# RWKV-7 layer on eight cores: the chunk ahead of a core's own tokens worked out for its last 32 tokens

### What is the reference?

```python
# one layer: x is (1, 2048, 1024) float32; 16 heads of 64
y = rms_norm(x, norm_g[0])
# RWKV-7 time mixing: per head a 64x64 state, one step per token
_, y = lax.scan(rwkv7_step, zeros, (r, decay, k, v, -kk, kk * a))
mean = jnp.mean(y, axis=-1, keepdims=True)
var = jnp.var(y, axis=-1, keepdims=True)
y = ((y - mean) * lax.rsqrt(var + RWKV_GN_EPS)).reshape(B, S, D) * ln_w + ln_b
bonus = jnp.sum(r_h * k_h * r_k, axis=-1, keepdims=True) * v_h
y = ((y + bonus.reshape(B, S, D)) * g) @ w_o
h = x + rms_norm(y, norm_g[1])
...
# conv_ffn(rms_norm(h, norm_g[2])): the convolution looks back two tokens
gate, up = jnp.split(x @ w_in, 2, axis=-1)
gate = sum(conv_w[FFN_CONV - 1 - s] * shift_right(gate, s) for s in range(FFN_CONV)) + conv_b
y = (silu(gate) * up) @ w_out
h = h + rms_norm(y, norm_g[3])
```

### What does the change do?

In chunk 13, every output step of the recurrence runs on columns 96 to 127 only. Chunk 15 no longer makes the state that would follow it (`tok` and `zn` are left out). In `finish_tokens` the split high/low product of chunk 13 with w_o is replaced by plain float32 products of its last 32 tokens. Each of four column tiles of 32 gives a quarter of the 1024 columns, so that token r, quarter j stands in partition 32j + r of one bank. Row sums over the four quarters are one product with a 0/1 matrix; norm, residual and turn are done on 128 x 256, and only two tokens are kept of it. Loads, buffers and the order on VectorE and ScalarE follow.

```diff
+AHEAD = 32
+FOLD = P // AHEAD
...
 def recur(...)
+    cols = lambda i: slice(C - AHEAD, C) if i == FIRST else slice(0, C)
+    def gather_fills(i):
+        return [("k", "dve")] + ([("tok", "act")] if i < NI - 1 else []) + [("rhs", "act")]
     def solve_fills(i):
-        f = [..., ("d1", "dve"), ("zn", "dve")]
+        f = [..., ("d1", "dve")] + ([("zn", "dve")] if i < NI - 1 else [])
...
-   attend(g, i, name, SB if name == "rb" else SK, owns[i - FIRST][:, :, SR:SR + C])
+   attend(g, i, name, SB if name == "rb" else SK, owns[i - FIRST][:, :, SR:SR + C], cols(i))
...
-   V.reciprocal(yn[g][:, half, :], yn[g][:, half, :]).then_inc(yn_ready[g], 1)
+   V.reciprocal(yn[g][:, half, cols(i)], yn[g][:, half, cols(i)]).then_inc(yn_ready[g], 1)
...   # cols(i) likewise in the matmuls and copies of Y, centred, var, in rb, rk, and in the gating
-   wait_taken(pe, g, i, "tok")
+   wait_taken(pe, g, i, "tok" if i < NI - 1 else "k")
...
 def finish_tokens(...)
-        pO = [bank[0:2], bank[2:4], bank[0:2]]; pT = bank[4:6]
+        pO = [bank[0:2], bank[2:4]]; pT = bank[4:6]; pA = bank[6]
...   # sync
-                for n in range(OC):
-                    sp.dma_start(h[n][:, :], x_rows[FIRST + n, :, :]).then_inc(x_loaded[n], 16)
+                for n in range(NB):
+                    sp.dma_start(h[n][:, :], x_rows[FIRST + 1 + n, :, :]).then_inc(x_loaded[n], 16)
+                for j in range(FOLD):
+                    group, of = slice(AHEAD * j, AHEAD * (j + 1)), slice(W4 * j, W4 * (j + 1))
+                    sp.dma_start(ahead_post[group, :], a["norm_g"][0, 1:2, of].to_broadcast([AHEAD, W4])).then_inc(ahead_loaded, 16)
+                    sp.dma_start(ahead_h[group, :], x_rows[FIRST, C - AHEAD:C, of]).then_inc(ahead_loaded, 16)
...   # tensor
                 def project(n):
                     pe.wait_ge(g_lo, CREDIT + n + 1)
-                    pe.wait_ge(scaled, CREDIT + HALVES * (n - 1))
-                    pe.wait_ge(squared, CREDIT + HALVES * (n - 1))
                     for q in range(KC):
                         if n == 0:
                             pe.wait_ge(wo_lo, q + 1)
-                        if n == OC - 1 and q == 3:
+                        if n == 1 and q in (2, 6):
+                            sum_ahead(q // 4)
+                        if n == 1 and q == KC - 1:
                             turn(0)
-                        if n == OC - 1 and q == KC - 1:
-                            turn(1)
+                            turn_ahead()
...
+                        if n == 0:
+                            project_ahead(q)
+                def project_ahead(q):
+                    for j in range(FOLD):
+                        mm = T_.matmul(pA[AHEAD * j:AHEAD * (j + 1), 0:W4], gated[0][:, q, C - AHEAD:C],
+                                       wo_raw[q][:, W4 * j:W4 * (j + 1)], start=(q == 0), stop=(q == KC - 1))
+                    mm.then_inc(ahead_made, 1)
+                def sum_ahead(n):
...
+                    T_.matmul(pA_sums[n], same_row, ahead_ss[n], start=True, stop=True).then_inc(ahead_summed, 1)
+                def turn_ahead():
+                    pe.wait_ge(ahead_hn_ready, 1)
+                    for c in range(W4 // P):
+                        mm = T_.transpose(bank[6][:, W4 + P * c:W4 + P * (c + 1)], ahead_hn[:, P * c:P * (c + 1)], k.ident[:, :])
...
                 keep_busy(28)
                 project(0)
+                ...   # the turn of conv_rows, before after project(1)
                 project(1)
-                project(2)
                 keep_busy(48)
-                turn(2)
+                turn(1)
...   # vector, after the low halves of w_o
+                low_g(1)
                 dve.wait_ge(post_loaded, 32)
                 dve.wait_ge(small_loaded, 48)
...
-                low_g(1)
                 weigh(0, 0)
                 add_rows(0)
-                low_g(2)
+                add_ahead()
+                low_w(0)
                 normalise(0)
-                ...
-                weigh(1, 0)
-                add_rows(1)
-                normalise(1)
+                normalise_ahead()
                 turned(0)
-                low_w(0)
-                low_y2(0)
-                turned(1)
-                weigh(2, 0)
-                add_rows(2)
-                low_y2(1)
-                normalise(2)
-                turned(2)
-                low_y2(2)
+                turned_ahead()
+                weigh(1, 0)
+                add_rows(1)
+                low_y2(0)
+                low_ahead()
+                normalise(1)
+                turned(1)
+                low_y2(1)
```

More of the change, by code:

```diff
@@ L1728, in recur @@
     order = {INV: [(i, name, e) for i in range(NI) for name, e in Inverse.fills()],
-             SOL: [(0, name, e) for name, e in gather_fills]}
+             SOL: [(0, name, e) for name, e in gather_fills(0)]}
     for i in range(NI):
@@ L1732, in recur @@
         if i + 1 < NI:
-            order[SOL] += [(i + 1, name, e) for name, e in gather_fills]
+            order[SOL] += [(i + 1, name, e) for name, e in gather_fills(i + 1)]
     chain_of, nth_fill, taker, nth_took = {}, {}, {}, {}
@@ L1890, in gate_half @@
                     pool.wait_ge(yn_ready[g], CREDIT + 2 * n + half + 1)
-                    G.tensor_tensor(gated[n][:, pairs, :], gated[n][:, pairs, :], yn[g][:, part, :], ALU.mult)\
+                    G.tensor_tensor(gated[n][:, pairs, cols(i)], gated[n][:, pairs, cols(i)], yn[g][:, part, cols(i)], ALU.mult)\
                      .then_inc(gated_ready[g], 1)
                     pool.wait_ge(gated_ready[g], CREDIT + 2 * n + half + 1)
-                    G.tensor_tensor(gated[n][:, pairs, :], gated[n][:, pairs, :], owns[n][:, pairs, SBV:SBV + C], ALU.add)\
+                    G.tensor_tensor(gated[n][:, pairs, cols(i)], gated[n][:, pairs, cols(i)],
+                                    owns[n][:, pairs, SBV:SBV + C][:, :, cols(i)], ALU.add)\
                      .then_inc(yg_ready[g], 1)
@@ L2047, in do @@
                             dve.wait_ge(cleared, NG + 2)
[L2048 to L2049 removed]
+                        of = slice(0, C) if name == "k" else cols(i)
+                        V.copy_predicated(dst[:, :, :].rearrange("p (a e) t -> p e a t", e=2)[:, :, :, of],
+                                          (before_all if name == "k" else upto_all)[:, :, :, of], both(b)[:, :, :, of])\
                          .then_inc(took["dve"][SOL][g], 1)
@@ L2077, in solve_step, with attend @@
                     mm.then_inc(filled[SOL][g], 1)
-                def attend(g, i, name, at, moving):
-                    Inverse.attend(nc, banks[g][SOL], rows[i % 2][:, g * GP:(g + 1) * GP, at:at + C], moving[:, g * GP:(g + 1) * GP, :])\
+                def attend(g, i, name, at, moving, of=slice(0, C)):
+                    Inverse.attend(nc, banks[g][SOL], rows[i % 2][:, g * GP:(g + 1) * GP, at:at + C],
+                                   moving[:, g * GP:(g + 1) * GP, :], of)\
                      .then_inc(filled[SOL][g], 1)
@@ L2179, in do @@
                                     left = U[g][:, p, part] if of == "U" else vals[i % 2][:, g * GP + p, part]
-                                    mm = T.matmul(out[part, p, :], left, att[g][:, 2 * p + h, :], start=False, stop=last,
+                                    mm = T.matmul(out[part, p, :], left, att[g][:, 2 * p + h, cols(i)], start=False, stop=last,
                                                   skip_group_check=True)
@@ L2254, in finish_tokens @@
         split = lambda s, x, part: w[:, x, KC // 2 * s + part, :]
+        W4 = D // FOLD
         post1 = sb("post_attention", [P, D]); post2 = sb("post_ffn", [P, D])
         g = [sb(f"g_split{s}", [P, 2, KC, P], f32r) for s in range(2)]
-        h = [token_memory[:, n * D:(n + 1) * D] for n in range(OC)]
+        h = [token_memory[:, n * D:(n + 1) * D] for n in range(NB)]
         hn = gated[0][:, :, :].rearrange("q c t -> q (c t)")
         scaled_o = shared[:, 2 * KC * WN:2 * KC * WN + D]; y2_raw = sb("y2_raw", [P, KC, P])
-        y2 = shared_rounded[:, 0:2 * KC * WN].rearrange("p (x c t) -> p x c t", x=2, c=KC)
+        y2 = shared_rounded[:, 0:2 * KC * TG].rearrange("p (x c t) -> p x c t", x=2, c=KC)
+        free = iter(range(2 * KC * TG, 2 * KC * WN, P))
+        wide = lambda: [shared[:, at:at + W4] for at in [next(free) for _ in range(W4 // P)]][0]
+        ahead_h, ahead_o, ahead_hn, ahead_post = wide(), wide(), wide(), wide()
+        same_row = shared[:, (at := next(free)):at + P]
+        at_small = next(free)
+        ahead_raw = shared[:, at_small:at_small + KC * HALO].rearrange("p (c t) -> p c t", c=KC)
+        ahead_ss = [shared[:, at_small + KC * HALO + n:at_small + KC * HALO + n + 1] for n in range(2)]
+        ahead_rs = [shared[:, at_small + KC * HALO + 2 + n:at_small + KC * HALO + 3 + n] for n in range(2)]
+        row_sums = [shared[:, at_small + 32 + AHEAD * n:at_small + 32 + AHEAD * (n + 1)] for n in range(3)]
```

(69 more changed lines are left out.)

114 lines of the change are left out of this document (63 added, 51 removed).

### Where does the old version spend its time?

How to read it: one execution, slowest core, us unless ns; L and a number is a source line. 1 busy time by engine, 2 the same in 40 slices (tenths; PEclk the granted TensorE clock), 3 DMA queues, 4 the chain that set the end, 5 groups by cost and what they waited for, 6 DMA issues and landing times. The chain is left out here.

```text
span 1459.2 us, 38140 instructions; the slowest of 8 cores (1424.9 to 1459.2 us)
## 1 busy us (share of the span) xinstructions
PE 1311.5 (90%) x15749; PEld 1168.6 (80%) x15749; DVE 981.4 (67%) x1529; ACT 798.4 (55%) x1439; POOL 557.7 (38%) x487
## 2 busy tenths in 40 slices
PE   2998898889879999977799999999999989999996
PEld 2897787778867778867688999999998777998885
DVE  5356877787799733328566777777777645777776
ACT  3466566667665411324276777777765424544444
POOL 3113323332464332633344455445544430243332
PEclk8999999999989999989799999999999999999999
DMA  6633652664568664253444223322411109366650
GB/s 154 136 40 96 123 109 83 110 113 82 143 158 199 177 174 131 80 159 93 161 146 133 68 83 90 90 82 69 133 48 51 45 30 247 83 176 176 174 173 30
DMA packets 152057, 169.62 MB, mean 116 GB/s; under 512 B 8830, under 2 KB 134990, under 8 KB 151886
## 3 DMA queue, kind: packets, MB, share of 16 engines
q1 hardware_dynamic: 151886, 167.18, 43.4%
HBM read 115.11 MB, written 52.04 MB: 115 GB/s over the span
## 5 line engine op out<-in xcount | busy, mean ns | idle before, releaser
L1644 DVE CAST_PREDICATED xb<-masks_memory,bank_inv 128x512 f16<-128x512 uint32 x176 | 121.4, 709 | 53.3 <-PE bank_inv L1686 52.2
L587 POOL TENSOR_TENSOR arena<-arena 128x256 f32<-128x256 f32 x64 | 52.7, 824 | 246.9 <-ACT arena L728 188.8
L2338 POOL TENSOR_TENSOR w_split<-w_raw,w_split 128x1024 fp32r<-128x1024 f32 x22 | 77.6, 3529 | 164.6 <-ACT w_split L2454 164.6
L1117 PE MATMUL pK<-mix_even,weights 128*128 128x256 f32 x768 | 118.1, 308 | 12.0 <-DVE weights L975 10.1
L1117 PEld LDWEIGHTS pK<-mix_even,weights 128*128 128x128 f32 x768 | 107.3, 205 | 15.5 <-DVE weights L975 10.5
L1117 PE MATMUL pK<-mix_odd,weights 128*128 128x256 f32 x768 | 117.0, 305 | 2.3 <-POOL mix_odd L596 2.3
L1612 ACT ACTIVATE mix_raw<-bank_inv 128x512 f16<-128x512 f32 x150 | 86.2, 597 | 48.6 <-PE bank_inv L1672 47.9
L1117 PEld LDWEIGHTS pK<-mix_odd,weights 128*128 128x128 f32 x768 | 106.1, 203 | 5.6 <-POOL mix_odd L596 3.1
L900 DVE SCALAR_TENSOR_TENSOR mix_raw<-mix_raw,vec,y_both 128x256 f32<-128x256 f32 x128 | 80.5, 692 | 0.6
L1874 POOL TENSOR_TENSOR z<-zc,ones_head 128x512 f32<-128x512 f32 x30 | 31.8, 1060 | 123.6 <-DVE zc L2016 123.6
L1962 ACT ACTIVATE res<-bank_sol 128x512 bf16<-128x512 f32 x96 | 57.3, 597 | 28.2 <-PE bank_sol L2141 15.0
(11 more groups left out here) (356 smaller groups left out, 3912.7 us busy)
## 6 DMA issues: line engine op xcount, KB each, us to landing
scratch_rows<-arena SPq DMA_DIRECT2D x64, 386.0 KB, 4.3
w_raw<-in_ffn_w_in_dram SPq DMA_DIRECT2D x44, 512.0 KB, 6.7
first_rows<-scratch_rows SPq DMA_DIRECT2D x16, 772.0 KB, 5.4
rows<-scratch_rows SPq DMA_DIRECT2D x16, 772.0 KB, 5.8
w_raw<-in_ffn_w_out_dram SPq DMA_DIRECT2D x22, 512.0 KB, 8.5
xb<-in_x_dram SPq DMA_DIRECT2D x8, 1024.0 KB, 16.7
y_normed<-y_both SPq DMA_DIRECT2D x8, 1024.0 KB, 16.7
y_both<-y_normed SPq DMA_DIRECT2D x7, 1028.0 KB, 9.1
```

The costliest lines, as they stand in the source:

```text
L587: G.tensor_tensor(out_rows[i][:, :, SA:SA + C], kk[i][:, :].rearrange("q (c t) -> q c t", t=C), ex[i][:, PRE, :, 0:C], ALU.mult).then_inc( ...
L1117: mm = T_.matmul(pK[p % 2][:, 0:T], wk[:, x, p, q, :], mix[tt % 2][:, y, q, :], start=(q == 0 and j == 0), stop=(q == KC - 1 and j == 2))
L1644: V.copy_predicated(self.halves_of_heads(table, m, part), self.halves(mask.bitcast(u32), m, part).unsqueeze(1).to_broadcast([P, self.GH, s ...
L2338: nc.gpsimd.tensor_tensor(split(f % 2, LO, OUT), raw[slot(f)][:, OUT, :], split(f % 2, HI, OUT).bitcast(f32), ALU.subtract).then_inc(w_lo_ ...
```

### What were the times without the change?

| | us |
|---|---|
| time, median of 3 runs | 1459.19 (1456.6 to 1470.34) |
| the profiled execution's own time | 1460.96 |
| its span, slowest core (2) | 1459.2 |
| spans of the 8 cores | 1424.9 to 1459.2 |
| TensorE busy in the span | 1311.5 (90%) |
| VectorE busy | 981.4 (67%) |
| ScalarE busy | 798.4 (55%) |
| GpSimd busy | 557.7 (38%) |

### Did it help?

Faster: a run takes 1.1% less time than it did.

Over 20 runs of each, the changed kernel takes 1446.49 us in the median (1425.44 to 1476.89) and the kernel before 1458.51 us (1442.31 to 1564.67). The ratio is 0.9892, 95% interval 0.9853 to 0.993: about 15.8 us less, between 10 and 21. The ratio is taken without the disturbed runs, in which the cores of one die run longer at a lower granted clock, as in the profiled execution after (medians of 1434.3 us at 0.954 and 1418.7 us at 0.967 on its two dies), so it is not quite that of the two medians. The profiled execution took 1442.3 us; its spans by core are 1410.1 to 1440.6 us (1424.9 to 1459.2 us before).

A forecast was written before the change was run, and what follows sets the result against it. The prediction took TensorE as the limit in both touched stretches, the finish stage and the recurrence. It summed 1459 - 11 (finish stage) - 7 (recurrence) = 1441 us, range 1431 to 1451.

The forecast's parts named there:

- the finish stage: Finish stage, TensorE the limit: one w_o projection and a wait go, small products and folded-row steps come; net about 11 us less.
- the recurrence: Recurrence, TensorE busy 21.70 of 23 us: 5 us from the chunk ahead, 3 us from the last chunk; 7 us counted.
- The output steps of the chunk ahead on 32 of its 128 columns: Recurrence, chunk 13: mask products, Y, centring and variance on fewer columns save about 2.5 us per group, 5 us in all.
- nearly in full: Recurrence: TensorE is busy 21.70 of 23 us, so TensorE time saved there counts almost wholly in the kernel's time.
- The last chunk without the state that would follow it: Recurrence, last chunk: transposes (1.07 us a group), the copies behind them and the state product go; estimated at 3 us.
- that discount: Recurrence: only 7 of the 8 us estimated for the chunk ahead and the last chunk were counted.
- a wait of 2.65 us: Finish stage: second w_o projection's wait for its input's low half, expected to go along with one projection of 12.8 us.
- the 32 small products of the 32 tokens: Finish stage: added f32 products, 32 rows by 256 columns; four overlapping column tiles at 0.25 us per group, about 2.5 us.
- The row sums and turns of the folded rows: Finish stage: sums and turns for the folded rows were to add about 1.5 us.
- The tail behind the last projection: Finish stage: the chain behind the last w_o projection, some 9.7 us, was to stay.
- The strongest way to the other side: Both stages: serial column tiles (7.7 us), weight loads and folded rows' small steps cancel the gain; time ends near 1460 us.

### Why was the prediction right in sum and wrong in its terms?

The forecast was 1441 us, 18 us less than before, from 11 us in the finish stage and 7 us in the recurrence. The kernel got 15.8 us faster (ratio 0.9892, interval 0.9853 to 0.993), but by stage it is 6.1 us and 10.4 us. The finish stage missed by 5 us and the recurrence by 3 us, in opposite directions, and the sum came out well partly by luck.

**The main cause.** Work was taken off TensorE, an engine that was nearly always busy, in two stages. In the interval of the chunk ahead of the core's own tokens it was busy 38.94 of 41.70 us before the change and 34.08 of 35.80 us after it. With those products wide again the recurrence takes back 4.2 us. Leaving out the last chunk's state gives 4.9 us, shown by putting it back alone. One w_o projection of 11.0 us fell away in the finish stage, for which 6.4 us of small products came in.

**The output steps of the chunk ahead on 32 of its 128 columns, forecast about 5 us: right.** They gave 5.5 us, what the recurrence gained beyond the last chunk's state. That TensorE's time counts there "nearly in full" held: with TensorE's products and two ScalarE steps back at full width, TensorE was busy 3.3 us more in that interval and the interval was 3.3 us longer, with VectorE no busier; over the stretch that the narrow columns touch, 4.2 of the 5.5 us were gone. What stayed narrow, the steps of VectorE, of GpSimd and the other ones of ScalarE, is left with 1.3 us, although VectorE lost 6.9 us of busy time in the interval and TensorE only 4.9 us.

**The last chunk without the state that would follow it, forecast 3 us: too small.** It measured 4.9 us. (Of the 5 and 3 us of the recurrence only 7 were counted; that discount wasn't borne out either.) The forecast had a price for the transposes alone, 1.07 us a group, which left 0.9 us for the copies behind them and for the state product of both groups. The state product alone keeps TensorE busy for 1.1 us a group (from 1157.03 us below). And in the last chunk each group is a chain with little beside it, so the product takes its wait with it, here for VectorE's step that takes the result (`zt`). The last group of core 7 shows it. Before the change 2.52 us pass from the start of VectorE's `U` to the next product that counts, which waits for `zt`:

```profile
1156.28 0.69 DVE L2053 SCALAR_TENSOR_TENSOR U<-bank_sol,x_sum 128x512 f32<-128x512 f32 x1 [4.89 <-PE bank_sol L2076]
1157.03 0.34 PE L2166 MATMUL bank_sol<-U,tok 128*64 128x64 f32 x4 [0.17 <-DVE U L2053]
...
1158.23 0.42 DVE L2060 TENSOR_TENSOR zt<-zc,bank_sol 128x256 f32<-128x256 f32 x1 [1.25 <-PE bank_sol L2166]
1158.80 1.16 PE L1553 MATMUL bank_sol<-w_raw,rows 64*128 64x128 f32 x16 [0.29 <-DVE zt L2060]
```

After it 0.83 us pass:

```profile
1144.40 0.69 DVE L2065 SCALAR_TENSOR_TENSOR U<-bank_sol,x_sum 128x512 f32<-128x512 f32 x1 [4.88 <-PE bank_sol L2088]
...
1145.23 1.16 PE L1557 MATMUL bank_sol<-w_raw,rows 64*128 64x128 f32 x16
```

That is 1.7 us of the 1.9 us by which the last stretch got shorter.

**The finish stage, forecast 11 us: the step that failed.** It measured 6.1 us, for two reasons, both in the price of TensorE's work.

First, a projection was priced at 12.83 us plus a wait of 2.65 us. These are core 2's, the slowest core and the one that the page shows. Six of the other cores had no such wait and took 34.5 or 34.6 us for the three projections where core 2 took 39.1 us; the seventh took 35.3 us. Of the 15.5 us, 4.5 us existed on one core of eight in one execution. After the change no core had a wait there.

Second, the 32 small products of the 32 tokens, in eight groups of four column tiles, were put at 2.5 us and cost 6.4 us. The forecast took a row of the trace, eight f32 instructions of 128x128 in 1.07 us, as a price for plain f32 products. Those are transposes, one record each; a real f32 product shows as two records, so the 32 records in 1.15 us beside it were 16 products. Nor did it put anything on changing between the small products and those of w_o. Measured, one product of 32 output rows and 256 columns takes 0.46 us when it can't overlap (with seven of the eight groups put in one column tile a group takes 1.84 us and the first projection 26.3 us). Four column tiles do overlap, and in full: in one block behind the projection a group of four takes 0.46 us, 3.7 us for all eight. Spread between the w_o products they cost 2.6 us more. The Trainium skill, "TensorEngine Tiling (Array Packing)", section Key Properties, says that tiles work independently and that changing the tiling mode drains TensorE. This case agrees on the first, with 1.84 us in one tile against 0.46 us in four. It fits the second: dropping seven of eight changes to and fro saved 2.6 us, 0.37 us each, but the operands' format changes there with the tiles (fp32r to plain f32), and no run tells the two apart.

With the 32 products in one block ahead of the first projection, where TensorE only did dummy transposes, the stage got 5.7 to 6.2 us shorter: nearly all that they cost lay on the path because of where they stood.

The row sums and turns of the folded rows, put at 1.5 us, added nothing: the last projection, into which they are set, took 12.4 us where it took 12.6 us with the turns of two whole chunks. With the tail, the next point, the misses account for the stage. The forecast's terms, 12.8 + 2.65 - 2.5 - 1.5, come to 11.5 us, and 11.5 - 4.5 - 3.9 + 1.7 + 1.4 = 6.2 us.

**The tail behind the last projection, said to stay at 9.7 us: it fell** from 9.95 to 8.55 us, counted from the start of the last product. All of it is ScalarE's squares of that projection starting earlier, their second half 0.43 us after the last product instead of 1.86 us; what follows takes 8.1 us in both. The order of one ScalarE step explains 0.4 us, shown by putting it back. The other 1.0 us is read from the traces only: before the change VectorE did a low half of turned rows, 1.29 us, ahead of the step that ScalarE waited for.

**The strongest way to the other side, 1460 us: didn't come.** It had the four column tiles run one after another, the weight loads keep the narrow products of the recurrence at their old pace, and the small steps for the folded rows hold up the second projection. Its figure for tiles run one after another, 7.7 us, was too low by half, as it would be 14.7 us (32 x 0.46); the tiles overlapped. The narrow products gained their 4.2 us. The small steps held nothing up, as the 12.4 us of the last projection show.

### What carries over to other kernels?

Price a removed piece from the median core, not from the slowest one that the page shows, and compare stage by stage from the start of one marker instruction; here the work ahead of the recurrence's first marker, which the change didn't touch, varied by 30 us between cores, and most of the touched stretches by a few tenths. Measure no more of an untouched stage than needed: the two chunks ahead of the changed one, equal in all kernels, varied by up to 3.4 us between cores. Price an added product by a row of the same operation, type and kind of result: transposes and f32 products differ in how many records and how much time one instruction is. Put small products of another tile shape in one block, and where the engine does only dummy work anyway: spread through the main products they cost 6.4 us, in one block behind them 3.8 us, in one block ahead of them, in place of dummy transposes, at most 0.7 us. Price a step dropped from a chain with the wait for its result: in the last group the state product took 1.1 us and dropping it gave 1.7 us.

### What did the runs show of the hardware?

Four 128x32 column tiles with plain f32 products of 256 columns ran four times as fast as one tile: 0.46 us against 1.84 us for the four. In the traces such a product shows as two records, and a transpose of f32 data as one. The Trainium skill's page "TensorE: Matmul & The Clock Gate", section Measured speedup vs the span model, has 2.38 times for three column tiles of 512 columns; this case's four reached 1.84 / 0.46 = 4.0. A change from full-width fp32r products to column tiles with plain f32 and back cost 0.37 us, nearly as much as a group of four such products.
